# Backward scan of a retention encoder layer: fewer and longer transfers, casts and stores moved, four state buffers

**Profiler page.** How to read it: one execution, slowest core, us unless ns; L and a number is a source line. 1 busy time by engine, 2 the same in 40 slices (tenths; PEclk the granted TensorE clock), 3 DMA queues, 4 the chain that set the end, 5 groups by cost and what they waited for, 6 DMA issues and landing times.

```text
span 2429.0 us, 40801 instructions; the slowest of 8 cores (2394.3 to 2429.0 us)
## 1 busy us (share of the span) xinstructions
PE 2211.7 (91%) x13825; PEld 1326.6 (55%) x14069; DVE 1309.0 (54%) x2155; ACT 959.8 (40%) x1673; POOL 1025.0 (42%) x1703
## 2 busy tenths in 40 slices
PE   3777799999699999999999857899999999999998
PEld 2333345454344545454444436677777777777774
DVE  3544465553545545473646426666666666666662
ACT  4444433241223324142323325444444455454442
POOL 2343343543435354453535233344444444444443
PEclk9898899999899999999999979999999999999999
DMA  9999999669787685958655663001111111111112
GB/s 183 241 249 218 185 198 237 228 193 223 212 189 252 181 250 186 240 214 227 205 193 202 205 229 117 27 36 56 62 59 53 53 53 53 53 53 45 36 36 87
DMA packets 127622, 365.47 MB, mean 150 GB/s; under 512 B 17984, under 2 KB 65728, under 8 KB 105792
## 3 DMA queue, kind: packets, MB, share of 16 engines
q1 hardware_dynamic: 89376, 324.55, 41.3%
q0 software_dynamic: 38048, 38.31, 12.6%
HBM read 333.23 MB, written 97.78 MB: 177 GB/s over the span
## 4 chain that ended last, share of the span: by engine, by line
PE 72%; DMA 12%; DVE 4%; POOL 4%; issue 3%; ACT 3%; SPq 1%; POOLq 0%; DVEq 0%; ACTq 0%
PE pb L643 25%; PE pb L685 24%; PE pb L703 12%; PE pb L636 8%; DMA rb_scr<-Rbf 6%; DMA x_scr<-xr 2%; DMA xr<-x 2%; DVE acc L1261 2%; POOL xr L1369 1%; DMA xb<-x_scr 1%; PE pb L650 1%; PE pb L657 1%; DMA qT<-dconst 1%; ACT acc L1024 1%; DVE R L1085 1%
## 5 line engine op out<-in xcount | busy, mean ns | idle before, releaser
L685 PE MATMUL pb<-HB,WUP 128*128 128x258 bf16 x5632 | 683.6, 275 | 41.2 <-DVE acc L1261 40.0
L1261 DVE SCALAR_TENSOR_TENSOR acc<-pb,cw,acc 128x512 f32<-128x512 f32 x704 | 526.2, 749 | 356.6 <-ACT acc L1024 318.5
L685 PEld LDWEIGHTS pb<-HB,WUP 128*128 128x128 bf16 x5632 | 547.9, 98 | 193.2 <-issue 55.9
L643 PE MATMUL pb<-hT,wbuf 128*128 128x512 bf16 x2236 | 526.3, 382 | 35.6 <-DVE tmp L1158 30.1
L1450 POOL TENSOR_TENSOR actT<-acc 128x128 bf16<-128x128 f32 x704 | 298.8, 456 | 505.2 <-DVE acc L1261 488.5
L1024 ACT ACTIVATE acc<-pb,cb,cw 128x512 f32<-128x512 f32 x352 | 273.1, 776 | 443.6 <-PE pb L685 443.6
L643 PEld LDWEIGHTS pb<-hT,wbuf 128*128 128x128 bf16 x2304 | 219.5, 98 | 269.7 <-issue 40.0
L703 PE MATMUL pb<-WDN,actT 128*128 128x512 bf16 x1294 | 333.8, 379 | 6.0
L703 PEld LDWEIGHTS pb<-WDN,actT 128*128 128x128 bf16 x1408 | 136.5, 98 | 100.5
L1085 DVE SCALAR_TENSOR_TENSOR R<-R,dc,pb 128x256 f32<-128x256 f32 x240 | 100.5, 475 | 128.6 <-ACT Rbf L896 71.8
L1417 POOL TENSOR_TENSOR sg<-tmp 128x512 bf16<-128x512 f32 x64 | 81.0, 1268 | 195.7 <-DVE tmp L1229 195.7
(11 more groups left out here) (141 smaller groups left out, 2517.4 us busy)
## 6 DMA issues: line engine op xcount, KB each, us to landing
wbuf<-wblk SPq DMA_DIRECT2D x131, 1024.0 KB, 7.5
xb<-x_scr SPq DMA_DIRECT2D x64, 512.0 KB, 4.1
xr<-x SPq DMA_DIRECT2D x32, 512.0 KB, 7.8
x_scr<-xr SPq DMA_DIRECT2D x32, 512.0 KB, 6.4
out<-xb SPq DMA_DIRECT2D x32, 512.0 KB, 2.7
sg<-x SPq DMA_DIRECT2D x22, 512.0 KB, 10.5
wup_b<-w_up POOLq DMA_DIRECT2D x11, 1024.0 KB, 38.3
WUP<-wup_b SPq DMA_DIRECT2D x11, 1024.0 KB, 19.3
```

The source lines that it names most:

```text
L643: ins = e.matmul(bank(*key), lhsT=w[:, kb, (b % 4) * 128:(b % 4) * 128 + 128], rhs=rhs[:, kb, :], start=(kb == 0), stop=(kb == 7))
L685: ins = e.matmul(pairs[K % 2][:, t * 512:t * 512 + 258], lhsT=WUP[ch // 4][:, kb, (ch % 4) * 128:(ch % 4) * 128 + 128], rhs=HB[j % 2][:, k ...
L1261: stt(out=a[:], in0=u[:, :, tap:tap + 256], scalar=cw[:, ch, tap:tap + 1], in1=a[:], op0=ALU.mult, op1=ALU.add).then_inc(f_cv, 1)
```

**Starting point.**

| | before |
|---|---|
| time, median of 3 runs (lowest to highest), us | 2467.95 (2435.91 to 2788.42) |
| the profiled execution: time / span of its slowest core, us | 2430.55 / 2429.0 |
| spans of the eight cores, us | 2394.3 to 2429.0 |
| busy in the span: PE / DVE / POOL / ACT | 91% / 54% / 42% / 40% |
| bytes moved by the core's DMA | 365.47 MB |
| first K projection starts, us | about 40 |
| issue of the last cast to scratch, us | 344.5 |

**Task.**

```python
# per batch element: SEQ = 4096, D_MODEL = 1024, CHUNK = 128, 4 heads, dk = 128, dv = 256
h = _rmsnorm(x, g_pre_mix)
proj = h @ w_in                                  # 1024 -> 7168
q, k, v, g, u, sv, a_ret, a_sgu = split(proj)
q, k = rotary(q), rotary(k) * dk ** -0.5
# retention, forward (m <= n) and backward (m > n), chunk by chunk:
#   o_n = sum gamma^|n-m| (q_n . k_m) v_m + cross term with a running state R
def step(state, kv_n):                           # kv_n = k_n^T (zeta * v_n), per head 128 x 256
    return decay_c * state + kv_n, state         # gives the state before chunk n
y_ret = (layernorm(fwd + bwd) * silu(g)) @ w_ret_o
y_sgu = (gelu(u) * spatial(layernorm(gelu(sv)))) @ w_sgu_o
x = x + _rmsnorm((sigmoid(a_ret) * y_ret + sigmoid(a_sgu) * y_sgu) @ w_out, g_post_mix)
x = x + _rmsnorm(conv_gated_mlp(_rmsnorm(x, g_pre_ffn)), g_post_ffn)
```

**Modification.**

- The rows of cosine and sine of a block are laid out on the host so that each partition reads one run of 2 KB (`cst`), in place of runs of 256 bytes in two transfers.
- For the rows of forward block 0 the backward pass no longer stores h, k and v.
- `CAST_R` has eight casts in place of twelve. The four others go into forward block 0: it issues nine in place of five, two between the SV chunks and seven after the scaling of k. One semaphore serves two casts, so a load waits for both of a pair.
- The bf16 copies of the state go round four buffers in place of two; the two more are the buffers `rbc` of the forward pass.
- The start: the squares of the first four chunks come ahead of the decay tables, which no longer hold up ScalarE and VectorE at the start but are made in chunks r = 6 to 14; their constants are loaded after x. The v weights come in two halves of rows, in runs of 4 KB, and both are awaited before the first v.
- The stores of weight buffers go one block of chunks later. k stores have one semaphore per slot. Eleven semaphores of the MLP's weights become six.

```diff
+UPG = [0, 2, 3, 4, 5, 0, 1, 2, 3, 4, 5]
+CAST_R = [0, 4, 8, 12, 16, 20, 25, 29]
...
-    cos_t = din("cos_t", [S, 64])
-    sin_t = din("sin_t", [S, 64])
+    cst = din("cst", [NST, 128, 512])
...
-            wkv = [T3[:, k] for k in range(3)]
+            wk_ = T3[:, 0]
+            wv_ = T3[:, 1:3].rearrange("p a k n -> p (a k n)").rearrange("p (k n) -> p k n", k=8)
...
+            rst = [r[:].rearrange("p h e -> p (h e)") for r in Rbf] + [r[:] for r in rbc]
...
-            d_cast = sems("d_cast", len(BLK) - NW)
-            d_kst, d_vst, d_rbst, d_hst = sem("d_kst"), sems("d_vst", 4), sems("d_rbst", 2), sems("d_hst", 2)
+            d_cast = sems("d_cast", (len(BLK) - NW) // 2)
+            d_kst, d_vst, d_rbst, d_hst = sems("d_kst", 4), sems("d_vst", 4), sems("d_rbst", 4), sems("d_hst", 2)
...
                 def load_cs(u):
                     if u >= 2:
                         e.wait_ge(v_rm, 4 * (u - 1))
-                    r = slice((NST - 1 - u) * T, (NST - u) * T)
-                    e.dma_start(out=cs[u % 2][:, 0], in_=cos_t[r, :].rearrange("(c p) j -> p c j", p=128)).then_inc(d_cs[u % 2], 16)
-                    e.dma_start(out=cs[u % 2][:, 1], in_=sin_t[r, :].rearrange("(c p) j -> p c j", p=128)).then_inc(d_cs[u % 2], 16)
+                    e.dma_start(out=rope[u % 2][:], in_=cst[NST - 1 - u]).then_inc(d_cs[u % 2], 16)
 
                 def store_rb(m):
                     e.wait_ge(a_rb, 2 * m + 2)
-                    e.dma_start(out=rb_scr[KV0 - 1 - m], in_=Rbf[(m + 1) % 2][:].rearrange("p h e -> p (h e)")).then_inc(
-                        d_rbst[m % 2], 16)
+                    e.dma_start(out=rb_scr[KV0 - 1 - m], in_=rst[m % 4]).then_inc(d_rbst[m % 4], 16)
...
                 load_x(0)
-                load_x(1)
-                e.dma_start(out=gcol[:], in_=gcols[:, :]).then_inc(d_const, 16)
+                e.dma_start(out=gcol[:], in_=gcols[:, :]).then_inc(d_gcol, 16)
                 e.dma_start(out=lgt, in_=logits[0:1, :].to_broadcast([128, 8])).then_inc(d_const, 16)
                 e.dma_start(out=cv[:], in_=cvec[:, :]).then_inc(d_const, 16)
+                load_x(1)
                 load_cs(0)
-                e.dma_start(out=dcs, in_=dconst[:, :, :]).then_inc(d_const, 16)
                 for q in range(2, NX):
                     load_x(q)
+                e.dma_start(out=dcs, in_=dconst[:, :, :]).then_inc(d_dc, 16)
+                load_cs(1)
                 e.dma_start(out=gposth[:], in_=rows[0:1, :].to_broadcast([128, D])).then_inc(d_c2w, 16)
                 e.dma_start(out=bspb, in_=bsprow.to_broadcast([128, 512]).rearrange("p (g n) -> p g n", g=4)).then_inc(d_c2w, 16)
                 e.dma_start(out=wspf, in_=wsp.rearrange("g p q -> p g q")).then_inc(d_c2w, 16)
-                load_cs(1)
...
-                    if r % CPS == 2:
+                    if r % CPS == 2 and s > 0:
                         e.wait_ge(v_hT, 4 * u + 4)
                         e.dma_start(out=h_scr[s], in_=hTb[s % 2][:].rearrange("p k t -> p (k t)")).then_inc(d_hst[s % 2], 16)
-                    e.wait_ge(g_rot, 2 * r + 2)
-                    e.dma_start(out=k_scr[s][:, c * 512:(c + 1) * 512], in_=kc[:, c, :]).then_inc(d_kst, 16)
-                    e.wait_ge(a_v, 2 * r + 2)
-                    e.dma_start(out=v_scr[s][:, c * D:(c + 1) * D], in_=v8[:, c, :]).then_inc(d_vst[c], 16)
+                    if s > 0:
+                        e.wait_ge(g_rot, 2 * r + 2)
+                        e.dma_start(out=k_scr[s][:, c * 512:(c + 1) * 512], in_=kc[:, c, :]).then_inc(d_kst[c], 16)
+                        e.wait_ge(a_v, 2 * r + 2)
+                        e.dma_start(out=v_scr[s][:, c * D:(c + 1) * D], in_=v8[:, c, :]).then_inc(d_vst[c], 16)
                     if r >= 2:
                         store_rb(r - 2)
-                    if r % 4 == 3 and u < NW:
-                        e.wait_ge(d_wc[u], 16)
-                        e.dma_start(out=wblk[u], in_=wbuf[u][:].rearrange("p k n -> p (k n)")).then_inc(d_wst, 16)
+                    if r % 4 == 3 and 1 <= u <= NW:
+                        e.wait_ge(d_wc[u - 1], 16)
+                        e.dma_start(out=wblk[u - 1], in_=wbuf[u - 1][:].rearrange("p k n -> p (k n)")).then_inc(d_wst, 16)
...
-                            e.wait_ge(d_cast[b - NW], 16)
+                            e.wait_ge(d_cast[(b - NW) // 2], 32)
...
-                    tokmm(p_k, ('K', r), hTb[s % 2], c, wkv[0])
+                    tokmm(p_k, ('K', r), hTb[s % 2], c, wk_)
+                    if r == 0:
+                        e.wait_ge(d_kv[1], 16)
+                        e.wait_ge(d_kv[2], 16)
                     for n in range(2):
-                        if r == 0:
-                            e.wait_ge(d_kv[1 + n], 16)
-                        tokmm(p_v, ('V', r, n), hTb[s % 2], c, wkv[1 + n])
+                        tokmm(p_v, ('V', r, n), hTb[s % 2], c, wv_[:, :, n * 512:(n + 1) * 512])
...
-                e.wait_ge(d_const, 16 * 4)
+                for q in range(4):
+                    square(q)
+                    if q > 0:
+                        normed(q - 1)
+                e.wait_ge(d_const, 16 * 2)
                 act(out=lg[:], in_=lgt, func=AF.Exp, scale=-1.0).then_inc(s_aset, 1)
                 act(out=lg[:], in_=lg[:], func=AF.Ln)._wait_ge(s_vset, 1).then_inc(s_aset, 1)
                 act(out=dc[:], in_=lg[:], func=AF.Exp, scale=128.0)._wait_ge(s_vset, 2).then_inc(s_aset, 1)
                 for h in range(4):
                     act(out=zf[:, h:h + 1], in_=cv[:, 0:1], func=AF.Exp, scale=lg[:, h:h + 1])
-                    act(out=zb[:, h:h + 1], in_=cv[:, 1:2], func=AF.Exp, scale=lg[:, 4 + h:5 + h])
-                    act(out=DT[:, h, :], in_=dcs[:, 0, :], func=AF.Exp, scale=lg[:, h:h + 1])
-                    act(out=XIF[:, h, :], in_=dcs[:, 2, :], func=AF.Exp, scale=lg[:, 4 + h:5 + h]).then_inc(s_aset, 1)
-                e.wait_ge(s_vset, 3)
-                for h in range(4):
-                    act(out=XIF[:, h, :], in_=dcs[:, 4, :], func=AF.Exp, scale=lg[:, h:h + 1])
-                    ins = act(out=XIB[:, h, :], in_=dcs[:, 5, :], func=AF.Exp, scale=lg[:, 4 + h:5 + h])
+                    ins = act(out=zb[:, h:h + 1], in_=cv[:, 1:2], func=AF.Exp, scale=lg[:, 4 + h:5 + h])
                 ins.then_inc(s_aset, 1)
-                for q in range(4):
-                    square(q)
-                    if q > 0:
-                        normed(q - 1)
+
+                def decay(h):
+                    if h < 4:
+                        act(out=DT[:, h, :], in_=dcs[:, 0, :], func=AF.Exp, scale=lg[:, h:h + 1])
+                        act(out=XIB[:, h, :], in_=dcs[:, 2, :], func=AF.Exp, scale=lg[:, 4 + h:5 + h]).then_inc(s_aset, 1)
+                    else:
+                        h = h - 4
+                        act(out=XIF[:, h, :], in_=dcs[:, 4, :], func=AF.Exp, scale=lg[:, h:h + 1])
+                        act(out=XIB[:, h, :], in_=dcs[:, 5, :], func=AF.Exp, scale=lg[:, 4 + h:5 + h])._wait_ge(
+                            s_z, 2 * h + 2).then_inc(s_aset, 1)
+
                 for r in range(NCHUNK):
                     i = NCHUNK - 1 - r
                     c = i % CPS
+                    if 6 <= r < 14:
+                        if r == 6:
+                            e.wait_ge(d_dc, 16)
+                        decay(r - 6)
                     if r + 3 < NCHUNK:
                         normed(r + 3)
                     if r + 4 < NCHUNK:
                             func=AF.Identity)._wait_ge(p_v, 2 * r + n + 1).then_inc(a_v, 1)
                     if r > 0:
                         m = r - 1
-                        if m >= 2:
-                            e.wait_ge(d_rbst[m % 2], 16 * (m // 2))
-                        rbf_copy(m, Rbf[(m + 1) % 2])
+                        if m >= 4:
+                            e.wait_ge(d_rbst[m % 4], 16 * (m // 4))
+                        rbf_copy(m, rst[m % 4])
...
+                    if 7 <= r < 11:
+                        h = r - 7
+                        tt(out=DT[:, h, :], in0=DT[:, h, :], in1=dcs[:, 1, :], op=ALU.mult)._wait_ge(s_aset, 5 + h)
+                        tt(out=XIB[:, h, :], in0=XIB[:, h, :], in1=dcs[:, 3, :], op=ALU.mult).then_inc(s_z, 1)
+                        tt(out=DT[:, h, :], in0=DT[:, h, :], in1=XIB[:, h, :], op=ALU.add)._wait_ge(
+                            s_z, 2 * h + 1).then_inc(s_z, 1)
+                    if r == 14:
+                        e.wait_ge(s_aset, 12)
                         e.tensor_scalar_mul(out=XIF[:], in0=XIF[:], scalar1=SC)
-                        e.tensor_scalar_mul(out=XIB[:], in0=XIB[:], scalar1=SC)
+                        e.tensor_scalar_mul(out=XIB[:], in0=XIB[:], scalar1=SC).then_inc(s_vset, 1)
...
-                for k in range(3):
-                    e.dma_start(out=wkv[k], in_=w_in[:, (k + 1) * 512:(k + 2) * 512].rearrange(
-                        "(kb p) c -> p kb c", p=128)).then_inc(d_kv[k], 16)
```

(68 more changed lines are left out.)

**Effect.** New time over old: 0.9872, so faster.

The changed kernel takes 2415.83 us, the median of 18 runs (2396.13 to 2753.62), and the kernel before 2440.63 us on the same chips, the median of 18 (2430.93 to 2788.42). The ratio is 0.9872 with a 95% interval of 0.9841 to 0.9903: faster by 1.3%, about 31 us. Some runs of both kernels have one die at a lower clock; the ratios here leave them out, which is why 31 us is more than the difference of the two medians.

What follows compares the result with a forecast made beforehand. The prediction took DMA transfers to bound the backward pass and block 0 to be full too. 50 us off the pass less 13 in block 0, about 37 off 2436, plus a few for the draw, gave 2402 us, range 2372 to 2440.

Steps and rivals of the forecast that it cites:

- the one at 0.43: Whole kernel: the outcome that its time stays within 2% of the kernel before, given a chance of 0.43.
- Transfers set the pace; work taken out shortens the stage nearly one for one.: Backward pass: DMA share 1.02 to 1.08 and a chain on state-copy stores mean removed DMA work shortens it nearly equally.
- Four moved casts are 33 us off the pass, and 50 us in all.: Backward pass: four casts at 8 us each leave it, 33 us; with the other savings 50 us is taken off.
- 10 to 15 us of waits in block 0.: Forward block 0: it gains the casts' 33 us, loses the stores' tail, and waits 10 to 15 us for weights.
- The sine rows save 20 to 25 us.: Backward pass: 8192 small packets costing 34 us become 1024 longer ones costing about 9, saving 20 to 25 us.
- The dropped stores are 9 us.: Backward pass: 2.5 MB of stores dropped, at the hardware queue's 0.28 MB/us, are 9 us of transfer work.
- The start gives 5 us that largely overlap.: Start: no 16.6 us wait for constants, but v weights must still land, so 5 us of gain that largely overlap.
- the 37 that the sum had there: Backward pass and block 0 together: 50 us off the pass less 13 of waits in block 0, about 37 us.

**Why the prediction was right, and where its reasons were not.**

The predicted time, 2402 us and about 34 us below the lowest time before, is close to the measured 31 us; of the three outcomes the likeliest by the forecast, faster by over 2% at 0.52, did not come, and the one at 0.43 did. The number was met with some luck: the steps that led there erred both ways.

**The main cause.** The kernel gained because four buffers for the bf16 copies of the state took the waits for their stores away. With them alone added to the kernel before, the ratio was 0.9873 (0.9811 to 0.9934), near that of the whole change, 0.9872; with two buffers put back into the changed kernel it was 0.9960 (0.9926 to 0.9993), and block 0 ended at 435.6 us, against 435.7 us before the change and 417.6 us with it. So without the buffers all the rest of the change is worth nothing by the end of block 0. The second part is the dropped stores of block 0's rows, which pay once the buffers are there: four buffers and dropped stores together, with nothing else of the change, ended block 0 at 418.2 us, four buffers alone at 430.7.

**"Transfers set the pace; work taken out shortens the stage nearly one for one."** This step failed in half. It held for the casts: with four more of them in the pass it ended 29.7 us later, where they were priced at 33. It failed in taking the DMA share of 1.02 to 1.08 for full engines and the store at the head of the chain for a sign of it, so that the buffers got no term of their own. With the four buffers and no byte taken out, the pass ended 18.4 us earlier, at 225 GB/s in the mean of the cores in place of 219. The share adds up the time of packets, and that depends on what else is under way: with the casts back in the pass the hardware queue, whose own transfers there were the same, counted 199.7 us of 16 engines in place of 181.4. What held up the pass before was the round from the state's update through its copy to the landing of its store, 10 us in the median and up to 24.6 us, with only two copies to overlap: ScalarE waited 121.9 us for these stores by the mean of the cores, 9.4 us with four buffers alone and 0.9 us with the whole change. Right behind it stood other transfers: with four buffers alone ScalarE waited 95.9 us for loads of x, where it had waited for none, and the pass was shorter by 18.4 us and not by 112.

**"Four moved casts are 33 us off the pass, and 50 us in all."** Right in size: with all twelve casts back in it the pass ended 29.7 us later, and the whole change took 48.5 us off it. But the 50 us had counted 20 to 25 for the sine rows, which gave nothing; the buffers, priced at nothing, stood in for them (13.2 us of the pass, when two were put back).

**"10 to 15 us of waits in block 0."** This term was mis-sized: block 0 took 30.4 us more (144.0 in place of 113.6). The prediction counted on about 150 us after which the DMA has room; the block lasted 113.6 us, with a share of 0.96 and TensorE busy in 112 of 113 us, so little could hide. Of the 30.4 us, about 7 are longer busy time of TensorE, 121.4 us at a granted clock of 0.93, against 114.3 us at 1.00 in the kernel with four buffers and dropped stores, where the casts had not been moved. (The kernel before itself has 110.8 us, but its trace lacks some records, 602 matmuls of a core against 626.) The mean clock is made of stretches at 1.2 and at 2.4 GHz: on core 0 it reads 1.00 up to 354 us, while TensorE works, and 0.50, which is 1.2 GHz, from 357 to 363 us and from 378 to 384 us, each time after TensorE had stood waiting for weights. The Trainium skill (TensorE: Matmul & The Clock Gate, Part 1) says that the gate follows how busy the array has been; the trace agrees, in the fall to 0.93 in the block that gained the waits. With the casts back in the pass, block 0 took 115.9 us and ended 1.6 us later than with the whole change. So moving them was neutral, where the sum had counted some 20 us of gain for it.

**"The sine rows save 20 to 25 us."** This failed. With the runs of 256 bytes back the packets of the hardware queue took 4.7 us more of 16 engines, and block 0 ended 1.3 us earlier. The estimate gave a small packet half the time of a mean one, 67 ns; spread over 7168 more packets on 16 engines, 4.7 us is about 10 ns for each of them. The Trainium skill (DMA: Bandwidth & Descriptors, Specifications) asks for at least 512 bytes for line rate. For these loads, whose results are wanted once in four chunks, no run shows a loss of stage time from being below it.

**"The dropped stores are 9 us."** Right in size: with them back in the changed kernel block 0 ended 7.7 us later. But they are paid for in block 0, not in the pass, which ended 1.5 us earlier with them.

**"The start gives 5 us that largely overlap."** Not tried alone. The trace has the first rotation of k 15.8 us earlier, but the chain of the slowest core then sits on the v weights, which landed 43 us after their issue. A kernel with all of the change and this rotation 9 us later ended block 0 no later.

**What stays open.** By the end of block 0 the gain is 18.1 us, half of the 37 that the sum had there, and it is accounted for. Another 10 us lie behind it, where neither kernel differs in its work; without them the gain would have been about half of the forecast one. From the end of block 0 to the end of the span the cores took 1975.2 us before and 1965.0 after, and 1969.6 to 1977.0 in the six other kernels, so it is of the size of the scatter between them. Also open is how much of the gain is the buffers' by themselves: 5.0 us by block 0's end when they are added to the kernel before, 18.0 when they are taken from the changed one (14.6 by the four cores whose clock was not lower in that execution). Added alone they shortened the mean span of the one profiled execution by 0.4%, while the timed runs gave 1.3%, with an interval of 0.7 to 1.9%. Part of this is the comparison: the profiled execution of the kernel before took 2430.55 us, and its timed runs on the chip of the four-buffer kernel began at 2443. Part of their gain is lost while the last stores still go out ahead of block 0.

**What to carry to other kernels.**

A high DMA share on a chain that sits on the store of a small ring of buffers is not yet a bandwidth limit: look at the engine that fills the ring. If it waits for its own stores chunk after chunk, try two more buffers before any saving of bytes; here that saving was worth nothing without them. Then look at what the same engine waits for next: here 112 us less of waiting for stores became 96 us of waiting for loads, and most of the waiting had only moved. Work moved to the next stage is only gained if that stage has slack in the very transfers that it shares; in a block where TensorE was busy all of the time at a DMA share of 0.96, the four moved casts cost 28.1 of the 29.7 us that they had saved, TensorE's lower clock included.

**What was not expected of the hardware.**

- 7168 more packets from runs of 256 bytes cost 4.7 us of 16 engines' time in a pass of 268 us, and no time of the stage that could be seen.
- The DMA share is a poor measure of what is left: by the mean of the cores the pass moved 219 GB/s at a share of 1.01 before, 225 at 1.05 with four buffers alone, about 222 at 0.90 with the whole change but two buffers, and 233 at 0.97 with the whole change.
- The eight cores fall into two groups in one execution. With four buffers alone, the pass ended at 288.8 to 292.0 us on four cores and at 315.1 to 321.3 us on the four others, all at the same work. In each of the pairs 0 and 1, 2 and 3, 4 and 5, 6 and 7 one core is early and the other late, and so it is, by 9 to 17 us, in the kernel before and the changed one; why, no run shows. The windows from 100 to 150 us show core 0, which ended late, already behind core 3:

```profile
100.00:150.00 50.00, 36.48 (x185) 18.25 (x188) 21.49 (x48) 21.26 (x36) 18.23 (x28) 0.90 1.03 245
```

```profile
100.00:150.00 50.00, 45.87 (x260) 22.93 (x259) 28.90 (x63) 28.05 (x46) 23.54 (x36) 0.97 1.04 264
```

Core 0 comes first; it ran 185 matmuls where core 3 ran 260, with 245 against 264 GB/s. Of the 27 us between their ends of the pass 16 were left at the end of block 0 (437.8 and 421.5 us), so a mean over the cores tells such kernels apart better than the slowest one.
